# Cache-page sums of a two-layer decoder step: four tokens added on VectorE ahead of TensorE's sums, and weight tiles issued by ScalarE

**Profile.** One profiled execution on the slowest core, in us unless ns is written; L12 is line 12 of the kernel. 1 busy time (PEld: TensorE's weight loads), 2 busy tenths in 40 slices (PEclk: granted clock), 3 DMA queues, 4 the chain that ended last, 5 costly groups with the idle time before them and its releaser, 6 DMA issues.

```text
span 2182.1 us, 46653 instructions
## 1 busy us (share of the span) xinstructions
PE 2114.5 (97%) x17762; PEld 1882.4 (86%) x17762; DVE 861.4 (39%) x1389; ACT 674.2 (31%) x1042; POOL 401.5 (18%) x570
## 2 busy tenths in 40 slices
PE   5999999999999999999999999999999899999999
PEld 4889898898899999999999999887777655558999
DVE  3333343242443343333333333443333266775221
ACT  5211111111132232121122223454454255663211
POOL 2101101010100004244325553012221200000000
PEclk9999999999999999999999999999999999999999
DMA  7776666757544554655443436788897631103442
GB/s 244 259 220 181 216 185 196 218 169 227 175 118 144 145 151 136 198 155 184 144 115 100 113 89 201 223 271 267 293 308 245 225 94 49 45 25 107 130 131 82
DMA packets 374984, 369.97 MB, mean 170 GB/s; under 512 B 17793, under 2 KB 289354, under 8 KB 374034
## 3 DMA queue, kind: packets, MB, share of 16 engines
q1 hardware_dynamic: 338562, 287.25, 43.9%
q0 software_dynamic: 20640, 63.51, 8.8%
q10 hardware_dynamic: 15616, 16.98, 2.2%
HBM read 335.67 MB, written 49.21 MB: 176 GB/s over the span
## 4 chain that ended last, share of the span: by engine, by line
PE 88%; DMA 4%; DVE 3%; issue 2%; ACT 1%; SPq 1%; POOL 0%; POOLq 0%; ACTq 0%; DVEq 0%
PE main L415 58%; PE main L1000 7%; PE acc L868 3%; PE aux L1208 3%; PE aux L1081 2%; PE main L1251 2%; PE acc L1276 2%; PE aux L1094 2%; PE acc L1143 1%; DMA x_stage<-x_prompt 1%; PE aux L926 1%; DMA xT_scr<-act 1%; DMA v_ring<-cache_sel_kv 1%; SPq L598 1%; DVE a_max L2189 1%
## 5 line engine op out<-in xcount | busy, mean ns | idle before, releaser
L415 PE MATMUL main<-act_hi,w_hi 128*128 128x260 f32 x3368 | 966.0, 287 | 5.2 <-DVE head_t L426 2.5
L415 PE MATMUL main<-act_lo,w_hi 128*128 128x260 f32 x3368 | 952.5, 283 | 0.0
L415 PE MATMUL main<-act_hi,w_lo 128*128 128x260 f32 x3368 | 952.2, 283 | 0.0
L415 PEld LDWEIGHTS main<-act_hi,w_hi 128*128 128x128 f32 x3368 | 635.6, 189 | 59.4 <-issue 52.9
L415 PEld LDWEIGHTS main<-act_lo,w_hi 128*128 128x128 f32 x3368 | 635.8, 189 | 0.2
L415 PEld LDWEIGHTS main<-act_hi,w_lo 128*128 128x128 f32 x3368 | 635.9, 189 | 0.0
L373 DVE TENSOR_TENSOR w_lo<-w_raw,w_hi 128x2048 fp32r<-128x2048 f32 x127 | 293.3, 2309 | 177.9 <-ACT w_hi L368 170.1
L368 ACT CAST w_hi<-w_raw 128x2048 fp32r<-128x2048 f32 x127 | 241.9, 1905 | 272.1 <-PE main L415 214.5
L1000 PE MATMUL main<-act_hi,w_hi 128*128 128x260 f32 x512 | 163.6, 320 | 0.0
L1000 PE MATMUL main<-act_hi,w_lo 128*128 128x260 f32 x512 | 145.8, 285 | 0.0
L1000 PE MATMUL main<-act_lo,w_hi 128*128 128x260 f32 x512 | 145.8, 285 | 0.0
(11 more groups left out here) (333 smaller groups left out, 2364.9 us busy)
## 6 DMA issues: line engine op xcount, KB each, us to landing
cmp_pages<-cache_cmp_kv SPq DMA_DIRECT2D x256, 256.0 KB, 3.6
w_raw<-w_in_odd SPq DMA_DIRECT2D x56, 1024.0 KB, 5.7
w_raw<-w_in_even SPq DMA_DIRECT2D x40, 1024.0 KB, 7.8
k_ring<-cache_sel_kv SPq DMA_DIRECT2D x128, 256.0 KB, 4.0
v_ring<-cache_sel_kv POOLq DMA_DIRECT2D x128, 256.0 KB, 4.9
w_raw<-w_out_even SPq DMA_DIRECT2D x16, 1024.0 KB, 6.7
win_kv_sample_out<-state_win_kv SPq DMA_DIRECT2D x8, 2044.0 KB, 10.3
w_raw<-w_out_odd SPq DMA_DIRECT2D x15, 1024.0 KB, 7.2
```

The lines of the kernel that those rows point to most:

```text
L415: ins = nc.tensor.matmul(MP[:, b, 0:HALF], w_, x_[:, b * HALF:(b + 1) * HALF], start=(k == 0 and q == 0), stop=(k == KT - 1 and q == 2))
```

**Starting point.**

| | us |
|---|---|
| median of 3 runs | 2181.13 (2180.28 to 2183.59) |
| the profiled execution, its own time | 2183.7 |
| its span, first to last instruction | 2182.1 |
| PE busy | 2114.5 (97%) |
| DVE busy | 861.4 (39%) |
| ACT busy | 674.2 (31%) |
| POOL busy | 401.5 (18%) |

**Computes.**

```python
def even_layer(x, ...):                       # 512 prompt rows and 8 sample rows, 2048 wide
    h = rmsnorm(x, norm_g)
    u, v, z_a, p, z_b = split_cols(h @ w_in, EVEN_SPLITS)      # w_in: 2048 x 5120
...
def block_views(kv_cmp, kv_sel):              # CMP_BLOCK = 64
    ...
    means = blocks(kv_cmp).astype(jnp.float32).mean(axis=2)
...
def nsa_sample(...):
    def past(pool):
        return pool[page_table].reshape(db, past_len, 2, C_KV_HEADS, HEAD_DIM)
    full_cmp = jnp.concatenate([past(pool_cmp), kv_cmp], axis=1)   # 8 samples x 16 pages x 128 tokens
```

**Patch.** A cache page's 128 tokens now lie four to a partition, in 32 partitions for each page, so that one unit of four pages fills the 128 partitions with four tokens each. VectorE adds these four tokens in two steps (2 x 512 columns, then 512), and TensorE sums over partitions with four matmuls of 128 columns each instead of four of 512. The unit's sums stand one pass later than before (passes 1 to 8 of a group instead of 0 to 7), after steps 14 and 30 instead of 11 and 27. ScalarE issues the even passes' weight tiles from the third on; SyncE issues the pages, without a loop. The means leave in 14 stores a group instead of two. In the first pass VectorE waits for the first scaled activation tile as well before the first weight split.

```diff
-    bm[p, 14 + p // 64] = 1.0 / 64
+    bm[p, 8 + p // 16] = 1.0 / 64
...
-            def page_units(i, c):
-
-                pages = [page_at(nc.sync, "cache_cmp_kv", 32 * i + 8 * s4 + c) for s4 in range(4)]
+            def page_unit(tile):
+
+                unit = 8 * (tile // 10) + tile % 10 - 1
+                pages = [page_at(nc.sync, "cache_cmp_kv", 4 * unit + r) for r in range(4)]
                 for kv in range(2):
-                    wait(sp, sem("pages_used"), 16 * i + 2 * c + kv + 1)
-                    for s4 in range(4):
-                        nc.sync.dma_start(PGT[:, kv, s4], pages[s4][:, kv * 512:(kv + 1) * 512]).then_inc(
-                            sem(f"pages_landed{kv}"), 16)
+                    sp.wait_ge(sem("pages_used"), 2 * unit + kv + 1)
+                    for r in range(4):
+                        src = pages[r][:, kv * 512:(kv + 1) * 512].rearrange("(p j) c -> p j c", j=4)
+                        nc.sync.dma_start(PGT[32 * r:32 * r + 32, kv], src).then_inc(sem(f"pages_landed{kv}"), 16)
...
-            with sp.Fori(0, PG) as i:
-                for c, (kind, e) in enumerate(EV):
-                    n, half = tile_no(N_EVEN_IN, 10, i, c)
-                    col = nc.sync.snap(EV_COL[kind] + (2 * i + e) * P, min_val=0, max_val=4992)
-                    load_w(sp, n, half, w_even[:, :, bass.ds(col, P)])
-                    if 1 <= c <= 8:
-                        page_units(i, c - 1)
+            for c in range(2):
+                load_w(sp, c, (0, c), w_even[:, :, EV_COL[EV[c][0]]:EV_COL[EV[c][0]] + P])
+            for tile in range(10 * PG):
+                if 1 <= tile % 10 <= 8:
+                    page_unit(tile)
...
-            def page_sums(i, c, kv):
-
-                wait(pe, sem(f"pages_landed{kv}"), 64 * (8 * i + c) + 64)
-                if c == 0:
-                    wait(pe, sem(f"means_staged{kv}"), i + 1)
-                for s4 in range(4):
-                    ins = nc.tensor.matmul(Y[32 * s4:32 * s4 + 32, kv, :], BM[:, 14 - 2 * c:46 - 2 * c],
-                                           PGT[:, kv, s4, :], start=(c == 0), stop=(c == 7))
+            def page_sums(i, u, kv):
+
+                group, low = u // 2, u % 2
+                pe.wait_ge(sem(f"pages_added{kv}"), 2 * (8 * i + u) + 2)
+                if u == 0:
+                    pe.wait_ge(sem(f"means_staged{kv}"), i + 1)
+                for q in range(4):
+                    at_ = 32 * ((group + q) % 4)
+                    ins = nc.tensor.matmul(Y[at_:at_ + 32, kv, q * P:(q + 1) * P], BM[:, 8 - 8 * low:40 - 8 * low],
+                                           PGT[:, kv, 0, q * P:(q + 1) * P], start=(low == 0), stop=(low == 1))
                 ins.then_inc(sem("pages_used"), 1)
...
-                        if c < 8 and step in (11, 27):
-                            page_sums(i, c, step // KT)
+                        if 1 <= c <= 8 and step in (14, 30):
+                            page_sums(i, c - 1, step // KT)
...
-                        if group == 3:
-                            page_sums(0, 0, 0)
-                            page_sums(0, 0, 1)
...
+            def load_even(n):
+
+                kind, e = EV[n % 10]
+                col = EV_COL[kind] + (2 * (n // 10) + e) * P
+                act.wait_ge(w_split, n + 1)
+                nc.scalar.dma_start(RAW[:, n % 2], w_even[:, :, col:col + P]).then_inc(w_landed[n % 2], 16)
+
+            load_even(2)
...
                     split_hi(act, nn, nhalf)
+                    if kind in ("v", "p") and n + 3 < N_EVEN_OUT:
+                        load_even(n + 3)
                     if kind == "u":
                         square_v(i, e)
                     elif kind in ("za", "zb"):
                         silu_z(n)
+                    if kind not in ("v", "p") and n + 3 < N_EVEN_OUT:
+                        load_even(n + 3)
...
+            def add_pages(i, c, kv):
+
+                if not 1 <= c <= 8:
+                    return
+                g = 8 * i + c - 1
+                dve.wait_ge(sem(f"pages_landed{kv}"), 64 * g + 64)
+                nc.vector.tensor_tensor(PGT[:, kv, 0:2], PGT[:, kv, 0:2], PGT[:, kv, 2:4], ALU.add).then_inc(
+                    sem(f"pages_added{kv}"), 1)
+                dve.wait_ge(sem(f"pages_added{kv}"), 2 * g + 1)
+                nc.vector.tensor_tensor(PGT[:, kv, 0], PGT[:, kv, 0], PGT[:, kv, 1], ALU.add).then_inc(
+                    sem(f"pages_added{kv}"), 1)
...
                 for b in range(2):
                     evac_scaled(dve, n, b, {"v": VT, "u": UT, "za": SZ, "zb": SZ}[kind], RSE)
+                    if b == 0:
+                        add_pages(i, c, 1)
...
                     split_lo(dve, nn, nhalf)
+                    add_pages(i, c, 0)
                     evac_even(i, c, kind, e)
```

More of the change, by code:

```diff
@@ L605, in _ @@
             for kv in range(2):
-                sp.wait_ge(sem(f"means_out{kv}"), 16 * PG + 16)
+                sp.wait_ge(sem(f"means_out{kv}"), 112 * PG + 16)
             nc.sync.dma_start(KMS[:], means_scr.rearrange("q p n -> p q n")).then_inc(sem("means_landed"), 16)
@@ L1010, in _ @@
             pe.wait_ge(sem("back_used"), 29)
-            pe.wait_ge(sem("gate_act"), 1)
+            pe.wait_ge(sem("z_act"), 4 * PG + 1)
             pe.wait_ge(sem("rows_read"), 41)
@@ L1375, in _ @@
                 if k % FIRST == 0:
-                    nc.scalar.copy(WH[:, 0, k:k + FIRST], RAW[:, 0, k:k + FIRST]).then_inc(sem("w_first_hi"), 1)
+                    nc.scalar.copy(WH[:, 0, k:k + FIRST], RAW[:, 0, k:k + FIRST])
                 hi_gained(k, g_even)
@@ L1396, in stage_means @@
                 wait(act, sem(f"means_staged{kv}"), i + 2)
-                nc.scalar.dma_start(means_scr[i, :, kv * 512:(kv + 1) * 512], dst[:, 0:512]).then_inc(sem(f"means_out{kv}"), 16)
+                for q in range(4):
+                    cols = slice(kv * 512 + q * P, kv * 512 + (q + 1) * P)
+                    nc.scalar.dma_start(means_scr[i, 0:P - 32 * q, cols], dst[32 * q:P, q * P:(q + 1) * P]).then_inc(
+                        sem(f"means_out{kv}"), 16)
+                    if q:
+                        nc.scalar.dma_start(means_scr[i, P - 32 * q:P, cols], dst[0:32 * q, q * P:(q + 1) * P]).then_inc(
+                            sem(f"means_out{kv}"), 16)
             def square_v(i, e):
@@ L1441, in _ @@
             for kv in range(2):
-                act.wait_ge(sem(f"means_out{kv}"), 16 * PG + 16)
+                act.wait_ge(sem(f"means_out{kv}"), 112 * PG + 16)
             def square_out(i, c):
@@ L1538, in z_silu @@
                 nc.scalar.activation(ZT[:], ZT[:], ACT.Silu).then_inc(sem("z_act"), 1)
-                act.wait_ge(sem("z_act"), 4 * PG + t_ + 1)
+                act.wait_ge(sem("z_act"), 4 * PG + 1 + t_ + 1)
                 nc.scalar.dma_start(szT_scr[t_], ZT[:]).then_inc(sem("z_out"), 16)
@@ L1547, in _ @@
                 act.wait_ge(evac[b], N_GATE + 2)
-            nc.scalar.activation(GTT[:], GTT[:], ACT.Sigmoid).then_inc(sem("gate_act"), 1)
+            nc.scalar.activation(GTT[:], GTT[:], ACT.Sigmoid).then_inc(sem("z_act"), 1)
             q_follow(KV, 0, True, True)
@@ L1717, in _ @@
                 if k % FIRST == 0:
-                    dve.wait_ge(sem("w_first_hi"), k // FIRST + 1)
+                    dve.wait_ge(sem("hi_done"), k + 1)
                     ins = nc.vector.tensor_tensor(WL[:, 0, k:k + FIRST], RAW[:, 0, k:k + FIRST],
@@ L1805, in evac_even @@
                     if e == 0:
-                        wait(dve, sem("means_out1"), 16 * i + 16)
+                        wait(dve, sem("means_out1"), 112 * i + 16)
                 elif kind == "u":
@@ L1809, in evac_even @@
                     if e == 0:
-                        wait(dve, sem("means_out0"), 16 * i + 16)
+                        wait(dve, sem("means_out0"), 112 * i + 16)
                 elif kind == "p":
```

**Predicted.** TensorE was taken to bound the even passes, with its page sums and mid-pass waits on the path. 2181 - 42 (cheaper sums) + 77 (waits for additions) + 1 (ScalarE's issues) = 2217 us, range 2192 to 2238.

**After the run.** Run time went up by 5.0%.

The changed kernel takes 2290.42 us (median of 3 runs, 2289.85 to 2290.57) against 2181.13 us before: a ratio of 1.0495, 95% interval 1.0481 to 1.0509, or 109 us more.

The account below looks back on a forecast made before the run.

Parts of the forecast that it names:

- The saving of 42 us: TensorE's page sums in even passes: two rounds less 0.33 us each, so 64 blocks give back about 42 us.
- The waits for the K half's additions: Mid-pass, TensorE after 15 of 32 steps waits for additions behind the weight split: 19 us a group, 77 us in all.
- The passes after v: The u pass: split ends at 212.04, additions at 214.0, TensorE there at 213.1, so 1 us of waiting.
- those after the pool chain: Split ends at 302.17, 8 us into the pass; TensorE waits about 4.5 us, two such units a group.
- the passes after u: Passes after norm_v: split ends at 228.67 and TensorE waits about 3.1 us, two such units a group.
- the pass with the second u: Not singled out in the prediction; among the four units of each group of eight put at 1 us of waiting.
- The V half's additions should hide: VectorE's additions for the V half have five free microseconds and should add no waiting.
- ScalarE's extra issues 1 us: ScalarE's extra issues in the changed kernel, put at 1 us in the sum.
- The pages still land a pass ahead: Cache pages were to land a pass ahead as before; no term for them in the sum.

**Why the prediction was right about the direction and wrong about the size.**

The prediction was 2217 us, made of 42 us saved by narrower sums, 77 us of TensorE's waits for VectorE's additions, and 1 us for ScalarE's issues. The direction and the first half of the cause were right: TensorE waits in mid-pass for additions that stand behind the split of the next weight tile. With the additions left out the kernel took 2189 us instead of 2290, and with only the order of addition and split swapped 2233 us. The cost came out at 109 us instead of 36, because one term was missing and two were too small. The main cause is TensorE's standing still for the additions, 92.5 us where 77 were computed, together with the half clock behind the long waits, about 40 us that the sum did not have at all.

- **The saving of 42 us: right.** A block of sums takes 0.57 us of TensorE's time between its neighbours when nothing is waited for, 1.21 us before: 64 times 0.64 is 41 us.
- **The waits for the K half's additions, computed as 19 us a group: 22 measured, and 92.5 us in all with the 3.0 us of the V half.** The passes after v (0.84 us for 1) and those after the pool chain (4.4 and 4.2 us for 4.5) came out as computed. Two sizes were off. In the passes after u, 3.1 us became 4.3 to 4.4, since the first addition took 2.55 us there and not 1.22: it falls on GpSimd's multiplication of the normalised v (3.32 us, begun at 250.84 in the trace). And in the pass with the second u, the K pages' own lateness made 1 us into 2.1 to 2.8 in three of the four groups.
- **"The V half's additions should hide": nearly.** TensorE waited for them in five of 32 places, 3.0 us in all, each time where VectorE had waited 3 to 4 us for the V half's pages.
- **The missing term: the clock.** The step that failed was to price a wait at its own length. All 16 waits over 4 us were followed by work at half the clock, as were three of the four of 2.0 to 2.8 us, with 0.50 granted for some 6 us behind a wait of 4.38; the waits near 1 us were not. Counted by the spacing of the matmuls behind these 19 waits, against 0.12 us at the full clock and with the sums' own matmuls included, the slow work lost about 40 us. With TensorE kept busy by 20 matmuls of zeros in the four longest waits of each group, the time fell from 2290 to 2256 us and the granted clock rose from 0.91 to 0.98, with the passes held up as long as before; the same count gives 7 us there, so the 33 us between the two counts agree with the 34 us measured. The Trainium skill, "TensorE: Matmul & The Clock Gate", Part 1, has the two levels, half the pulses when idle and all when busy; the trace agrees, with 0.50 and 1.00.
- **"ScalarE's extra issues 1 us": measured 13.** With two stores a group in place of 14 the kernel took 2277 us. ScalarE is not free while it issues: 14 stores put 9.6 us between a copy and the next high split where two put 2.9, and the low split, the two evictions and the next pass stand behind that. About 6 us of the 13 are waits of TensorE for an eviction or a low split behind the last pass of a group, which are gone with two stores; where the rest comes from is open.
- **"The pages still land a pass ahead": true of most K halves, less of the V halves.** VectorE waited for the pages ahead of 4 of the 32 additions of a K half and 12 of the 32 of a V half, 29.3 us in all. A page that is written to 32 partitions kept the DMA engines busy for 53.0% of 290 us in the kernel without additions, one over 128 partitions for 36.9% in the kernel before with the second queue, for the same 34 to 35 MB. Without the additions this costs 34 us, since that kernel fell from 2189 to 2156 us when the pages were loaded over 128 partitions as before; what it costs with them, where TensorE waits for VectorE anyway, no run shows. The Trainium skill, "SBUF — State Buffer", section "Door 1: The DMA port swizzle", says that 32 partitions reach only half of the 16 ports. The runs agree that it is slower, by 45% in engine time per byte, worked out from these shares and MB, and not by a factor of two; whether the ports are the reason they do not show.
- **ScalarE as the second queue: no cost.** Put alone into the kernel before it gave 2181 us, ratio 0.9994.

By the runs, 41 us saved, 13 lost by the stores, 34 by the page layout and 101 by the additions make 107 of the 109 us. By the trace of the changed kernel, 37 us less in the sums, 43 us more in TensorE's other work, mostly the low clock, and 101 us more of idle TensorE (92.5 of them waits for additions) make 107 as well; this second sum closes by itself, since the 43 us are what is left of the busy time. The two are cuts of the same loss and don't match term by term: a wait for an addition also covers late pages.

**What to carry to other kernels.**

Work put ahead of a bottleneck engine costs nothing only if it ends before the engine arrives in every pass: read, for each kind of pass, when the helper's last instruction before it ends, and compare that with the step at which its result is wanted. A wait of some microseconds on TensorE has to be priced with the slow stretch behind it, here up to 6 us at half clock behind a wait of 4.4, which added up to about 40 us on top of 92.5 us of waiting. Where a new layout changes how many partitions a transfer writes, or how many stores a compute engine issues, both belong in the sum, even if they hide behind something larger at first.

**What the runs showed of the hardware that was not expected.**

- Four tokens to each of 32 partitions, instead of one to each of 128, with 2 KB runs in both: the pages went from 36.9% of 16 engines over 290 us for 34.75 MB, which is 49 us of one engine per MB, to 53.0% for 34.40 MB, which is 71 us. The weight tiles, unchanged, went with it, from 27.2% to 37.5% for the same 22.02 MB. With the layout alone put back into the kernel without additions, the pages took 38.2% for 36.73 MB, 48 us per MB.
- An addition on VectorE that begins while GpSimd multiplies took 2.55 us instead of 1.22. The Trainium skill, "GPSIMD Engine Reference", section 1, names the SBUF interfaces that GpSimd shares with VectorE, with contention where an instruction has two SBUF inputs; the row agrees, but the low split with two such inputs that overlapped the same multiplication took its usual 2.28 us. That split had begun first (250.49 against 250.84 us), and the multiplication took 3.32 us. With the additions ahead of the split, the multiplication began under the first addition instead, at 238.45 us, and took 2.25 us; the second addition, begun during it, took 1.90 us instead of 0.69. In these rows the slower one is the one that began later.
- A store of the means issued by ScalarE, of 16 to 64 KB, took mostly 0.44 to 0.68 us of its queue's time; the issue of a weight tile of 1 MB took 0.37 to 0.40 us.
